# A two-block transformer kernel: the Fourier mixer on folded halves of time, state-space tables and blocks scheduled closer together

### Which function is being tuned?

```python
z = h @ w_in[l]
u, f, q, k, v = jnp.split(z, splits, axis=-1)
y_ssm = s5_mixer(u, ...)
y_fft = fourier_mixer(f, w_fft[l])
y_att = window_attention(q, k, v, sink[l])
y = jnp.concatenate([y_ssm, y_fft, y_att], axis=-1) @ w_out[l]
...
def fourier_mixer(f, w_fft):
    ff = f.astype(jnp.float32).reshape(bsz, seq, FFT_HEADS, HEAD_DIM)
    mixed = jnp.fft.fft2(ff, axes=(1, 3), norm='ortho').real.astype(f.dtype)
    return jnp.einsum('bshd,hde->bshe', mixed, w_fft).reshape(bsz, seq, FFT_WIDTH)
...
def s5_mixer(u, ...):                      # 24 groups of 16 channels, 64 states, two directions
    for d, rev in ((0, False), (1, True)):
        bu = lax.complex(einsum(uf, b_bar[d].real), einsum(uf, b_bar[d].imag))
        _, h_dir = lax.associative_scan(_scan_combine, (a, bu), reverse=rev, axis=1)
        states.append(h_dir)
    h = states[0] + states[1]
    y = einsum(h.real, c_re) - einsum(h.imag, c_im) + d_skip * u
    y = jax.nn.gelu(y)
    return y * jax.nn.sigmoid(y @ w_glu)
```

### Which lines change?

The input sequence of the Fourier mixer is folded about its middle on VectorE (`fft_eo`): a half of sums of mirrored positions, which only the cosines need, and a half of differences, which only the sines need; position 512 goes by itself (`fft_n`) and is added in `fft_out`. Both transforms then run over four groups of 128 positions. Panels 8 and 9 of `w_in` come first, and the Fourier mixer follows panel 2. The table steps and the state-space steps get shorter distances, a table block's transposes (`tab_k`) and the matmuls behind them (`tab_ko`) become separate steps, `U` lies at another address and is loaded in a step of its own ahead of the last tables, and the rotation tables `Cb` have two buffers.

```diff
-W_IN_ORDER = (0, 1, 2, 8, 9, 6, 7, 3, 4, 5)
+W_IN_ORDER = (8, 9, 0, 1, 2, 6, 7, 3, 4, 5)
...
                     for i, n, t in zip(first, ns, pre):
                         self.put("ev", t)
-                        if half:
+                        if half and i == first[-1]:
+                            late = (n, t)
+                        elif half:
                             self.panel_done(n, t)
                         yield (i, t) if half else None
+                    while half == 0 and self.splits < NW:
+                        self.split()
...
+            if late:
+                self.panel_done(*late)
+                late = None
...
-        def made_k(b0):
+        def turn_k(b0):
             p.put("tab_k", b0)
             p.put("tab_wst", b0)
+
+        def made_k(b0):
             p.put("tab_ko", b0)
             p.put("tab_kst", b0)
 
...
             p.put("tab_v", b0)
             p.put("tab_vst", b0)
             if n:
-                made_k(b0 - GB)
+                turn_k(b0 - GB)
             yield
             p.put("tab_w", b0)
+            if n > 5:
+                made_k(b0 - GB)
             yield
             if n < 6:
                 p.put("tab_cs", n)
                 p.put("tab_cst", n)
+                if n:
+                    made_k(b0 - GB)
                 yield
+        turn_k(NG - GB)
+        yield
         made_k(NG - GB)
         p.had.add("tables")
...
     def ssm():
+        while ("tab_cst", 5) not in p.had or n_us[0] < 3:
+            yield 1.0
+        p.put("u_load")
         while not made():
             yield 1.0
         p.put("ssm_load")
-        yield 14.0
+        yield 7.0
         p.pe(1.8, "ssm_x", 0)
         p.put("ssm_r", 0)
         yield 1.0
         for b in range(6):
             p.put("ssm_rot", b, 0)
-            yield 1.5
+            yield 1.2
             p.put("ssm_rot", b, 1)
-            yield 2.5
+            yield 1.8
             p.put("ssm_scan", b, 1)
-            yield 1.5
+            yield 1.2
...
-            yield 2.0
+            yield 1.4
...
     def fourier():
-        p.put("fft_w", p.hold[0])
-        for tp in range(8):
-            p.pe(0.9, "fft_c", tp, p.hold[1])
+        for tp in range(4):
+            p.pe(0.9, "fft_c", tp, p.hold[0], p.hold[1])
             p.poll()
-        for tp in range(8):
+        p.pe(0.5, "fft_n")
+        for tp in range(4):
             p.pe(3.4, "fft_s", tp, p.hold[2], p.hold[3])
             p.poll()
-        p.pe(3.4, "fft_mid")
+        p.pe(1.8, "fft_mid")
         p.poll()
...
         for _ in tab:
-            yield 2.6
+            yield 2.0
...
-    p.beside(tables_left(), 22.0)
+    p.beside(tables_left(), 18.0)
     p.beside(ssm())
     for r in p.gemm("w_in", W_IN_ORDER, 3):
         if r is not None:
...
             if r[0] < 3:
                 p.put("u_store", r[0], r[1])
                 n_us[0] += 1
-                if r[0] == 0:
-                    p.put("fft_load")
-            if r[0] == 9:
-                fourier()
+                if r[0] == 1:
+                    p.pe(1.8, "fft_w")
+                elif r[0] == 2:
+                    fourier()
+            if r[0] == 8:
+                p.put("fft_load")
+            if r[0] in (8, 9):
+                p.put("fft_eo", r[0] - 8)
...
-        FA = [FA6[:, n, :, :] for n in range(6)]
-        FA += [uT[:, 0, 4 * n:4 * n + 4, :].rearrange("p t k -> p (t k)").rearrange("p (a b) -> p a b", a=2) for n in range(2)]
+        FA = [FA6[:, n, :, :] for n in range(4)]
+        fe = FA6[:, 4:6, :, :].rearrange("p n a b -> p n (a b)")
...
+        Cbs = [Cb0[:, :, :, :], uT[:, 0, :, :].rearrange("p (i g) k -> p i g k", i=2)]
...
-            def fft_w(hold):
+            def fft_w():
                 w.wait_ge(*done("d_fw", "wf"))
-                w.wait_ge(*done(*hold))
+                w.wait_ge(*done("apD", "t", 0, 1, 7))
                 for pr in range(2):
                     for i in range(2):
                         q = (pr * 2 + i) * 128
-                        m = pe.matmul(PSB[0][:, q:q + 128], c64[:, i, :], wf[:, pr, :], start=True, stop=True)
+                        m = pe.matmul(PSS[:, 0, q:q + 128], c64[:, i, :], wf[:, pr, :], start=True, stop=True)
                 m.then_inc(*mark("fft", "w"))
 
-            def fft_c(tp, hold):
+            def fft_c(tp, *hold):
                 w.wait_ge(*done("fftD", "wc"))
-                if tp == 1:
-                    w.wait_ge(*done(*hold))
-                if tp >= 2:
+                if tp < 2:
+                    w.wait_ge(*done(*hold[tp]))
+                else:
                     w.wait_ge(*(done("fftA", tp - 2) if tp % 2 else done("fftD", "c", tp - 2)))
+                c = slice(tp * 128, tp * 128 + 128)
                 for pr in range(2):
-                    w.wait_ge(*z_done(8 + pr))
-                    m = pe.matmul(PSB[tp % 2][:, pr * 256:pr * 256 + 256], fT[:, pr, tp * 128:tp * 128 + 128],
-                                  WC[:, pr, :, :].rearrange("p a b -> p (a b)"), start=True, stop=True)
+                    w.wait_ge(*done("fftD", "eo", pr))
+                    for i, part in enumerate((fe, fT)):
+                        q = pr * 256 + i * 128
+                        m = pe.matmul(PSB[tp % 2][:, q:q + 128], part[:, pr, c], WC[:, pr, i, :], start=True, stop=True)
                 m.then_inc(*mark("fft", "c", tp))
 
+            def fft_n():
+                for pr in range(2):
+                    m = pe.matmul(PSS[:, 0, 2 + pr:3 + pr], WC[:, pr, 0, :], fT[:, pr, 512:513], start=True, stop=True)
+                m.then_inc(*mark("fft", "n"))
+
             def fft_s(tp, *hold):
-                w.wait_ge(*done(f"d_q{tp % 4}", tp))
-                w.wait_ge(*done("fftA", 7))
-                w.wait_ge(*done("fftD", "c", 6))
+                w.wait_ge(*done(f"d_q{tp}", tp))
+                w.wait_ge(*done("fftA", 3))
+                w.wait_ge(*done("fftD", "c", 2))
                 if tp == 0:
                     for h in hold:
                         w.wait_ge(*done(*h))
                 for i in range(2):
                     for pr in range(2):
                         m = pe.matmul(PSB[2 * i + pr][:, :], FA[tp][:, pr, i * 128:i * 128 + 128],
-                                      dft[tp % 4][:, i * 512:i * 512 + 512], start=tp == 0, stop=tp == 7)
+                                      dft[tp][:, i * 512:i * 512 + 512], start=tp == 0, stop=tp == 3)
                 m.then_inc(*mark("fft", "s", tp))
 
             def fft_mid():
-                w.wait_ge(*done("d_alt"))
-                w.wait_ge(*done("apD", "t", 0, 1, 7))
+                w.wait_ge(*done("d_mix", "alt"))
+                w.wait_ge(*done("fftD", "n"))
                 for pr in range(2):
-                    for tp in range(8):
-                        m = pe.matmul(PSS[:, 0, pr:pr + 1], FA[tp][:, pr, 0:128], alt[:, :], start=tp == 0, stop=tp == 7)
+                    for tp in range(4):
+                        m = pe.matmul(PSS[:, 0, pr:pr + 1], FA[tp][:, pr, 0:128], alt[:, 0:1], start=tp == 0, stop=tp == 3)
...
                 t0, t1 = Mt[:, 0, :, :], Mt[:, 1, :, :]
                 w.wait_ge(*done("ssm", "x", b))
-                w.wait_ge(*done("d_lc", b))
+                w.wait_ge(*done(f"d_lc{b % 2}", b))
+                if b:
+                    w.wait_ge(*done("ssmD", "h2", b - 1))
...
+            def fft_eo(pr):
+                f, back, e = fT[:, pr, 1:512], fT[:, pr, 1023:512:-1], fe[:, pr, :]
+                w.wait_ge(*z_done(8 + pr))
+                v.tensor_copy(e[:, 0:1], fT[:, pr, 0:1]).then_inc(*step("fftD"))
+                tt(e[:, 1:512], f, back, ALU.add).then_inc(*step("fftD"))
+                w.wait_ge(*last("fftD"))
+                tt(f, f, back, ALU.subtract).then_inc(*mark("fftD", "eo", pr))
...
             def fft_out(pr):
-                Pb, Qb, st = PSB[pr], PSB[2 + pr], fT[:, pr, :]
-                w.wait_ge(*done("fft", "s", 7))
-                v.tensor_copy(st[:, 0:512], Pb[:, :]).then_inc(*mark("fftD", "a", pr))
+                Pb, Qb, st, n512 = PSB[pr], PSB[2 + pr], fT[:, pr, :], alt[:, 1 + pr:2 + pr]
+                w.wait_ge(*done("fft", "s", 3))
+                w.wait_ge(*done("fftD", "n"))
+                ts(st[:, 0:512:2], Pb[:, 0:512:2], n512, ALU.add).then_inc(*step("fftD"))
+                ts(st[:, 1:512:2], Pb[:, 1:512:2], n512, ALU.subtract).then_inc(*mark("fftD", "a", pr))
                 w.wait_ge(*last("fftD"))
                 tt(st[:, 513:1024], st[:, 1:512], Qb[:, 1:512], ALU.subtract).then_inc(*step("fftD"))
                 w.wait_ge(*last("fftD"))
                 tt(st[:, 0:512], st[:, 0:512], Qb[:, :], ALU.add).then_inc(*mark("fftD", "b", pr))
                 w.wait_ge(*last("fftD"))
                 w.wait_ge(*done("fft", "mid"))
-                v.tensor_copy(st[:, 512:513], PSS[:, 0, pr:pr + 1]).then_inc(*mark("fftD", "st", pr))
```

(76 more changed lines are left out.)

1 line of the change is left out of this document (added).

### What does the profiler show before the change?

How to read it: one execution, slowest core, us unless ns; L and a number is a source line. 1 busy time by engine, 2 the same in 40 slices (tenths; PEclk the granted TensorE clock), 3 DMA queues, 4 the chain that set the end, 5 groups by cost and what they waited for, 6 DMA issues and landing times.

```text
span 2727.3 us, 31627 instructions
## 1 busy us (share of the span) xinstructions
PE 2613.6 (96%) x12542; PEld 2082.2 (76%) x12542; DVE 1460.0 (54%) x1881; ACT 1028.4 (38%) x1600; POOL 1095.9 (40%) x605
## 2 busy tenths in 40 slices
PE   6789989999999999999999999999999999999997
PEld 3657757777888878877777788888788888888885
DVE  5646657697778722265756432433556655422225
ACT  4412654464544411345454331211354433312112
POOL 1322114346666554452211133322353655534444
PEclk8999999999999999999999999999999999999998
DMA  6444257322222333232123122111424232423322
GB/s 249 179 140 109 74 179 285 116 70 69 83 89 82 119 127 148 86 132 73 47 70 116 55 80 77 49 49 49 141 92 154 85 116 101 155 103 145 112 81 85
DMA packets 109619, 297.92 MB, mean 109 GB/s; under 512 B 13344, under 2 KB 28192, under 8 KB 109472
## 3 DMA queue, kind: packets, MB, share of 16 engines
q1 hardware_dynamic: 102592, 275.36, 29.6%
q10 hardware_dynamic: 3456, 10.73, 1.0%
q0 software_dynamic: 3424, 9.81, 1.0%
HBM read 233.09 MB, written 62.76 MB: 108 GB/s over the span
## 4 chain that ended last, share of the span: by engine, by line
PE 70%; DVE 5%; POOL 2%; ACT 1%; issue 1%; DMA 1%; SPq 0%; POOLq 0%; DVEq 0%; ACTq 0%
PE ps L1698 15%; PE ps L1700 15%; PE ps L1699 15%; PE ps L1732 5%; PE ps L1734 5%; PE ps L1733 5%; PE pc L1732 1%; PE pc L1734 1%; PE pc L1733 1%; PE pss L2026 1%; POOL whl L3448 1%; PE pc L2078 1%; PE pc L2080 1%; PE pc L2079 1%; DVE pad L2104 0%
## 5 line engine op out<-in xcount | busy, mean ns | idle before, releaser
L3448 POOL TENSOR_TENSOR whl<-wraw,whl 128x1024 fp32r<-128x1024 f32 (+2 forms) x309 | 648.4, 2104 | 1217.8 <-ACT whl L2918 1217.4
L1698 PE MATMUL ps<-act,whl 128*128 128x512 f32 x1824 | 732.3, 401 | 35.1 <-DVE act L2098 8.3
L1699 PE MATMUL ps<-act,whl 128*128 128x512 f32 x1824 | 714.5, 392 | 0.0
L1700 PE MATMUL ps<-act,whl 128*128 128x512 f32 x1824 | 714.3, 392 | 0.0
L1698 PEld LDWEIGHTS ps<-act,whl 128*128 128x128 f32 x1824 | 344.8, 189 | 132.1 <-issue 38.5
L2918 ACT ACTIVATE whl<-wraw 128x1024 fp32r<-128x1024 f32 (+2 forms) x309 | 267.8, 868 | 443.5 <-PE ps L1700 359.0
L1700 PEld LDWEIGHTS ps<-act,whl 128*128 128x128 f32 x1824 | 344.9, 189 | 73.4
L1699 PEld LDWEIGHTS ps<-act,whl 128*128 128x128 f32 x1824 | 345.4, 189 | 72.5 <-issue 4.1
L2098 DVE TENSOR_TENSOR y<-y,ps 128x512 f32<-128x512 f32 x176 | 121.0, 688 | 359.1 <-PE ps L1700 358.9
L1698 PE MATMUL ps<-hid,whl 128*128 128x512 f32 x544 | 214.4, 394 | 0.4
L1700 PE MATMUL ps<-hid,whl 128*128 128x512 f32 x544 | 212.2, 390 | 0.0
(11 more groups left out here) (402 smaller groups left out, 4205.9 us busy)
## 6 DMA issues: line engine op xcount, KB each, us to landing
wraw<-in_w_in SPq DMA_DIRECT2D x63, 512.0 KB, 3.3
wraw<-in_f1u SPq DMA_DIRECT2D x72, 256.0 KB, 2.8
wraw<-in_f2d SPq DMA_DIRECT2D x36, 512.0 KB, 3.3
wraw<-in_w_out SPq DMA_DIRECT2D x32, 512.0 KB, 3.3
x<-in_w_ada SPq DMA_DIRECT2D x32, 512.0 KB, 7.2
hid<-hscr SPq DMA_DIRECT2D x29, 512.0 KB, 6.5
xs<-y SPq DMA_DIRECT2D x24, 512.0 KB, 6.3
wraw<-in_f2u SPq DMA_DIRECT2D x48, 256.0 KB, 3.1
```

The lines of the kernel that those rows point to most:

```text
L1698: pe.matmul(PSB[g.bank][:, :], hi, x_hi, start=e == 0, stop=False)
L1699: pe.matmul(PSB[g.bank][:, :], hi, x_lo, start=False, stop=False)
L1700: m = pe.matmul(PSB[g.bank][:, :], lo, x_hi, start=False, stop=e == len(ks) - 1)
L3448: return g_.tensor_tensor(out, a, b, op)
```

### How long did it take before?

| | before |
|---|---|
| time, median of 3 | 2736.72 us (2732.39 to 2737.16) |
| the profiled execution's own time | 2729.13 us |
| its span | 2727.3 us |
| TensorE busy | 2613.6 us (96%) |
| VectorE busy | 1460.0 us (54%) |
| ScalarE busy | 1028.4 us (38%) |
| GpSimd busy | 1095.9 us (40%) |
| mean granted TensorE clock | 0.986 |
| TensorE's share of the chain that ended last | 70% |

### What did the forecast say?

The prediction took TensorE to bound the kernel. It summed 14.4 + 6.5 + 4 + 2 - 2 = 25 us less, so 2712 us, range 2697 to 2726 us.

### Faster or slower?

The edit saved 1.1% of the run time.

| | before | after |
|---|---|---|
| time, median | 2736.94 us (4 runs, 2732.39 to 2738.58) | 2704.16 us (4 runs, 2701.75 to 2704.93) |
| the profiled execution's own time | 2729.13 us | 2704.01 us |
| its span | 2727.3 us | 2702.2 us |
| TensorE busy | 2613.6 us | 2591.1 us |
| VectorE busy | 1460.0 us | 1479.8 us |

The ratio is 0.9886, with a 95% interval of 0.987 to 0.9902. In the two profiles the difference is 25.1 us, in the medians 32.8 us: the profiled execution of before was 7.8 us faster than its median. The kernel before was timed again beside the experiments, with medians of 2732.33 us (13 runs) and 2733.14 us (19 runs). So the gain is 25 us by the profiles and 28 to 33 us by the medians. It lies ahead of the first store of the residual (`xs<-y`), which starts at 520.6 us before and at 493.7 us after, 26.9 us sooner; behind it 1.8 us are given back.

The account below looks back on a forecast made before the run.

Parts of the forecast that it names:

- Work taken off TensorE there should come off the end almost whole: Stretch the change touches, about 80 to 420 us: TensorE is busy, few gaps belong to other engines, so removed work saves time.
- 14.4 us from the position transform: Fourier mixer's position transform: four steps instead of eight, halving 28.8 us of TensorE, to save 14.4 us.
- 6.5 us from the channel transform: Channel transform ahead of the position transform: half as many steps, halving matmuls and eviction waits, to save about 6.5 us.
- Nothing from the middle column: Fourier middle column halves but saves nothing: the next projection waits 2.45 us for VectorE's combination of four result banks.
- 4 us from the tables: Table blocks: transposes and matmuls no longer back to back, so 4 us of the 11.3 us wait for ScalarE returns.
- 2 us from the gated unit: Gated unit: state-space output is stored and reloaded before attention ends, removing about 2 us, part of a 3.64 us gap.
- 2 us lost as attention runs out of filler: Last attention units: they lose state-space blocks as filler, charged at 2 us, an estimate.
- denser steps that stop TensorE: Tables, scans, attention: steps outrun VectorE and ScalarE; tripled wait (22.6 us more) plus attention's loss gives about 2742 us.

### Why was the prediction right in size, and where its reasoning failed?

The main cause: the folded Fourier mixer takes some 18 us of TensorE out of a stretch in which TensorE sets the time (28.8 us of position matmuls became 14.6 us, and with both transforms done twice the kernel was 18 us slower), and the closer tables and state-space blocks keep the state-space mixer ahead of attention, without which that saving turns into a wait of 22.5 us. In ratios to the kernel before, where 0.001 is 2.7 us:

| | distances of before | closer distances |
|---|---|---|
| both transforms done twice | 0.9984 | 0.9952 |
| folded transforms | 1.0005 | 0.9886 |

With the distances of before, halving the transforms made the kernel 6 us slower (0.0021); with the closer ones it made it 18 us faster (0.0066). With the transforms done twice the closer distances are worth 9 us, with the folded ones 32 us.

**"Work taken off TensorE there should come off the end almost whole", because it is busy for 2613.6 of 2727.3 us.** This is the step that failed. Of the 20.4 us of matmuls between the doubled and the folded mixer 18 us did come off, but only in company of the other half of the change, for which the prediction had 4 us and 2 us; with the distances of before nothing came off. The planner puts state-space steps at set distances from each other, behind the tables; the end of attention follows from the TensorE work that is put ahead of it. Fewer Fourier matmuls pull attention's end forward and leave the state-space mixer about where it is. In the kernel before the two ended within 1 us of each other (last output matmuls at 368.5 and 369.5 us), so there was no room. With the folded mixer and the old distances they ended at 371.1 and 346.0 us, and TensorE waited 22.5 us in one piece for the GELU; with the transforms done twice and the old distances they ended at 367.9 and 368.9 us, and it waited 1.4 us. Most of the 32 us that the old distances cost in the folded kernel can be read from the traces: the 22.5 us, a gated unit longer by 4.5 us behind that wait (20.1 us in place of 15.6 us), and 3.7 us more of waits in the tables and ahead of the channel transform (21.0 and 17.3 us). The two start times stood in the trace of before and were not compared.

**14.4 us from the position transform.** Right: the matmul groups went from 28.8 to 14.6 us, 14.2 us less.

**6.5 us from the channel transform, half of its 8.9 us of matmuls and 4.6 us of waits** (half would be 6.75 us). Both parts went otherwise. The matmuls fell by 2.5 us, to 6.4 us, and not by half: there are as many of them, 32, and with 128 columns in place of 256 one took 275 to 288 ns in place of 423 ns. The waits went to none, but not by the halving: in the folded kernel with only the table steps of before, TensorE waits 5.1 us there for an eviction by ScalarE.

**Nothing from the middle column, as a shorter step only lengthens the wait behind it.** It saved 1.4 us. The step became 2.2 us shorter and the wait only 0.8 us longer (3.24 us for 2.45 us): from the start of the middle column to the next panel it is 6.48 us before (191.52 to 198.00) and 5.08 us after (174.81 to 179.89). VectorE, for which that panel waits, had itself waited 1.73 us for the middle matmuls in the kernel before:

```profile
195.65 0.16 DVE L2433 COPY fT<-pss 128x1 f32<-128x1 f32 x1 [1.73 <-PE pss L1954]
```

These three savings, 14.2, 2.5 and 1.4 us, are as much as the 18.1 us by which the panel behind the mixer starts sooner; the 4.6 us of waits that went ahead of the channel transform and the 6.0 us that came in the tables nearly cancel.

**4 us from the tables, as the 11.3 us wait shrinks.** The size is near what the old table steps alone cost, 6 us by the ratio and 3.0 us by the start of the gated unit (368.7 and 365.7 us), but the mechanism was wrong. The 11.3 us ahead of the table matmuls went to zero, and 17.3 us came up ahead of the transposes, which now outrun the engines that make their operands: ScalarE waits 35.7 us there for VectorE, and VectorE is busy for 44.7 of the 50 us from 90 to 140 us (26.2 before). With the table steps of before in the folded kernel the waits are 12.7 and 3.8 us in the tables and 5.1 us ahead of the channel transform, 21.6 us against 17.3 us. So what the closer table steps won is the wait ahead of the channel transform, which the prediction had put down to the halving.

**2 us from the gated unit.** Too small: it got 5.6 us shorter. 3.4 us of that are waits, and 1.8 us the third group of matmuls, 7.11 us where 5.31 us had been taken by the first. From 400 to 420 us of the kernel before the granted clock was 0.76, a mean of the two levels of 1.2 and 2.4 GHz, behind TensorE's waits; in the kernel after it was 1.00 from 365.7 to 395 us. But it is no gain of the closer state-space blocks by themselves: with only their distances put back, the gated unit took 21.3 us in place of 15.6 us, started 6.1 us sooner and ended at 380.9 us, where it ends at 381.3 us with the closer ones.

**2 us lost as attention runs out of filler.** Not seen in the sum. Waits for attention's copies of the probabilities (`pt`) went from 1.3 to 3.4 us, but 3.4 us of waits for VectorE's small per-row values (`small`), which attention's scores wait for, went to none, and from the panel behind the Fourier mixer to the gated unit it is 186.2 us before and 185.8 us after.

**The sum** was 25 us and 2712 us. The two profiles differ by 25.1 us, the medians by 32.8 us. That the sum fits the profiles is in part luck: the channel transform's matmuls were put too high and attention's loss did not show, the middle column and the gated unit were put too low, and nothing in the sum stood for the condition that held it up. Of the 8 us by which the medians differ from the forecast, 4 us can be the kernel before, which was timed at 2732 to 2733 us beside the experiments; the rest is not explained, as the profiles do not show it. The way to a slower kernel that the prediction named, denser steps that stop TensorE, came true in small: the table waits grew by 6 us and not by the 22.6 us that would have hurt. The danger lay on the other side, in the distances of before, with which the fold would have been worthless.

The windows of the two kernels behind this, 372.00 to 394.60 us, first the one with the folded mixer and both old distances, then the one with the transforms done twice and both old distances. The columns are busy us and instructions of TensorE, its weight loads, VectorE, ScalarE and GpSimd, then granted clock, DMA share and GB/s.

```profile
372.00:394.60 22.60, 0.19 (x2) 0.00 (x0) 2.08 (x3) 4.13 (x6) 0.00 (x0) 0.57 0.68 214
```

```profile
372.00:394.60 22.60, 20.23 (x67) 12.31 (x68) 10.59 (x18) 10.97 (x16) 0.00 (x0) 1.00 0.80 279
```

The compute engines are nearly idle in the first, and all but GpSimd at work in the second. In the first there is only the chain of store, load, copy and GELU, and no matmul placed beside it.

How the 22.5 us divide was read from one more kernel, the folded one with both old distances. With the modulation's copy put behind the GELU the wait was 15.1 us. With the copy ahead, the GELU, whose data had been loaded, waited with that copy for a row whose load was issued at 386.4 us: ScalarE took the two in order. The Trainium skill says as much in "PSUM — Partial Sum Buffer", section "Engine vs sequencer instructions": the queues of ScalarE, VectorE and GpSimd are strictly first in, first out. The trace agrees: the GELU's data had landed by 386.3 us, ScalarE was idle until the copy at 391.04 us, and the GELU came behind it and a table load of 1.3 us, at 393.5 us.

What stays open: the order of the panels, the address of `U` and the second rotation buffer were in every experiment and were not taken back one by one. With the transforms done twice and the old distances they leave a ratio of 0.9984, some 4 us, in a kernel whose doubled mixer is also not quite that of before (3.8 us more of channel matmuls, a shorter middle column).

### What carries over to other kernels?

When a bottleneck engine is the clock of a static schedule, work taken out of it moves everything that is placed by its time and nothing that is placed by distances or by another engine's chain. Before crediting the saving, compare where each side chain ends with where it is needed: the two last starts in the trace of before, 368.5 and 369.5 us, said that there was 1 us of room for 20 us of saving. Test such pairs as a two-by-two: here one part undone at a time showed 4 and 6 us, close to the noise, where both together cost 32 us.

### What did the runs show of the hardware?

The fold's additions on VectorE, 128 x 511 elements with the second operand read backwards, took 0.68 us for the first panel and 2.81 us for the second. The timeline of the kernel after, GpSimd and VectorE:

```profile
105.94 0.68 DVE L2131 TENSOR_TENSOR FA<-fT 128x511 f32<-128x511 f32 x1
...
106.80 5.59 POOL L3493 TENSOR_TENSOR whl<-wraw,whl 128x1024 fp32r<-128x1024 f32 x2
...
107.33 2.81 DVE L2131 TENSOR_TENSOR FA<-fT 128x511 f32<-128x511 f32 x1
```

The first took what a forward operation takes, so reading backwards was no cost by itself; forward and undisturbed in the same kernel:

```profile
117.34 0.69 DVE L2131 TENSOR_TENSOR tab<-tab 128x512 f32<-128x512 f32 x1
```

The slow one started 0.5 us after GpSimd had begun the first of two elementwise operations on SBUF, which took 2.80 us by itself and 5.59 us with the second (times on GpSimd are rough). The Trainium skill, "SBUF — State Buffer", section "Summary: rules for kernel authors", states that when a VectorE operation has two SBUF inputs while a GpSimd operation reads SBUF, the second to issue blocks until the first is done. The trace agrees in kind: GpSimd's first operation ended at 109.60 us and VectorE's at 110.14 us, 0.54 us behind it, and the fold's subtraction that followed, beside GpSimd's second operation, took 2.76 us where the first panel's had taken 0.69 us.
